# Prologue of a two-layer decoder trunk: first weight slot behind x's first tile, q made tile by tile, one mean, first bias by an fp32 product

## The chip, the cores and the metric

The kernel runs on one core of a Trainium2 chip, in one launch. Its engines are named as in the profile: PE (TensorE, with its weight loads as PEld), DVE (VectorE), ACT (ScalarE), POOL (GpSimd) and SP (SyncE, which here only issues DMAs). The metric is device time in microseconds, lower is better.

## The reference

A decoder trunk of two layers over 512 tokens of width 1024, one batch. Layer 0 mixes tokens with causal attention of 16 heads and a forget gate, layer 1 with a gated convolution of three taps. After each mixer comes a normalised residual, a gate, and a projected per-layer embedding. The part that matters here is the input of layer 0:

```python
h = rmsnorm(x, norm_pre[0])          # x * rsqrt(mean(x*x) + 1e-6) * g
proj = h @ w_in                      # q | k | v | z | f
log_f = log_sigmoid(f + b_f)
c = cumsum(log_f, axis=tokens)
logits = q k^T / sqrt(64) + c[t] - c[s], masked above the diagonal
o = softmax(logits) v
y = (o * silu(z)) @ w_out
```

## The kernel before

Everything lies transposed: features on the 128 partitions in 8 tiles (KT), tokens in the free dimension (512). The division by the root mean square is applied after the projections, as a row `rs` of factors, so products can begin before the mean is known.

An fp32 product is made of three rounded ones: each operand is split into a high part and a rest, `act_hi`/`act_lo` and `w_hi`/`w_lo`, and PE adds hi·hi, lo·hi and hi·lo in PSUM. One output tile of 128 features is a "slot" of weights, 512 KB, and 24 products of 512 columns. Slots 0 to 3 are q, k, v and z of the first pair of heads, slots 4 to 7 of the second pair, and so on. A slot's way: SP loads it into one of two raw buffers (`w_raw`), ACT casts it (`w_hi`, line 468), POOL subtracts (`w_lo`, line 410, four instructions a slot) and raises `w_ready`. The load of a slot waits until the slot two earlier has left its raw buffer (`load_slot`, line 319). SP's queue is strictly in the written order, and so are the queues of all other engines.

In the prologue ACT makes, for each tile of x, act_hi (line 485) and a square (line 490); DVE makes act_lo (729) and adds some of the squares (735); PE multiplies each tile with the forget gate's weights (1057, 1058) and takes four products with a matrix of 1/1024 (1067), which sum squares over partitions. Then q and k follow, high weights first, then low (1074 to 1078).

The forget gate's chain runs beside it: mean, `ln_ms` (496), `rs` (498), then `f_abs`, exp and ln on ACT and a running sum on DVE (`f_negc`, line 748, which raises `f_chain`). SP stores f_negc to DRAM (341) and loads it back for each head, one row spread over 128 partitions, as a bias tile in four pieces of 64, 128, 192 and 256 KB (`load_bias`, 329). POOL adds the causal mask to the four diagonal blocks (`mask`, 418).

After the prologue the work goes in turns of 16 groups. Turn 0 projects pair 0, without attention; turn m projects pair m and attends to pair m-1. In a turn, scores of 8 query blocks (line 1110) stand between the products of the four slots; DVE adds bias (764), ACT takes exp (523), DVE normalises (773), PE transposes the result (1042), in groups 3, 4, 5 and 6 for the first head. In turn 0 ACT casts slot 3 at group 5, slot 4 at group 8, and slots 5 and 6 at group 14; then its turn 1 begins with the first exp.

Of the kernel before, what the change touches and what calls it, by code (L numbers as in the profile page):

```python
# [23 lines left out]
ALU = mybir.AluOpType  # L24
ACT = mybir.ActivationFunctionType

P = 128
SEQ = 512
D = 1024
# [58 lines left out]
SUMS = {1: [0], 3: [2, 1], 5: [4]}  # L88
MEANS = {3: 3, 5: 4}
# [26 lines left out]
def trunk(nc, xT_in, pT_in, weights, f_in, b_f_in, pre_in, post_in, pe_in, taps_in, outT):  # L116
# [6 lines left out]
    with ctx:  # L123
        def sb(name, shape, dt=F32, at=ctx):
            return at.enter_context(nc.sbuf_tensor(name, shape, dt))

        def sem(name):
            return ctx.enter_context(nc.semaphore(name))
# [9 lines left out]
        future = sb("future", [P, P])  # L138
# [25 lines left out]
        x_sq = [sb(f"x_sq{k}", [P, SEQ], at=f_part) for k in range(KT)]  # L164
# [48 lines left out]
        ps_wide = ps_tr[2]  # L213
        ps_ple = [ps_sc[0], ps_sc[1], ps_tr[0], ps_tr[1]]
# [27 lines left out]
        negc_stored = sem("negc_stored")  # L242
        bias_loaded = [sem(f"bias_loaded{h}") for h in range(2)]
# [71 lines left out]
        def _(sp):  # L315
# [73 lines left out]
        def _(pool):  # L389
# [24 lines left out]
            def mask(a, h):  # L414
                pool.wait_ge(bias_loaded[h], 64 * a + 64)
                for i in range(TT):
                    diagonal = bias[h][:, i, i * P:(i + 1) * P]
                    nc.gpsimd.tensor_tensor(diagonal, diagonal, future[:], ALU.add).then_inc(bias_ready[h], 1)  # L418

            def turn(m):  # L420
                weight_lo(3 + 4 * m, 3)
                weight_lo(4 + 4 * m, 4)
                mask(m, 0)
                weight_lo(5 + 4 * m, 5)
                weight_lo(6 + 4 * m, 6)
                mask(m, 1)
# [8 lines left out]
            with pool.Fori(0, PAIRS) as m:  # L435
                turn(m)
# [24 lines left out]
        def _(act):  # L461
# [17 lines left out]

            log_exp_tables()  # L480
            act.wait_ge(g_loaded[0], 16)
            for k in range(KT):
# [7 lines left out]
                nc.scalar.activation(x_sq[k][:], xT[:, k, :], ACT.Square).then_inc(x_sq_act, 1)  # L490
            weight_hi(0, 0)
# [15 lines left out]
            weight_hi(1, 1)  # L507
# [9 lines left out]
            weight_hi(2, 2)  # L517
# [206 lines left out]
        def _(dve):  # L724
            added = 0
            for k in range(KT):
# [5 lines left out]
                for other in SUMS.get(k, []):  # L732
                    dve.wait_ge(x_sq_act, k + 1)
                    wait(dve, x_sum, added)
                    nc.vector.tensor_tensor(x_sq[k][:], x_sq[other][:], x_sq[k][:], ALU.add).then_inc(x_sum, 1)
                    added += 1
# [9 lines left out]
            dve.wait_ge(f_floor, 1)  # L746
            dve.wait_ge(f_act, 3)
            nc.vector.tensor_tensor_scan(f_negc[:], f_ln[:], f_min[:], 0.0, ALU.add, ALU.subtract).then_inc(f_chain, 1)
# [38 lines left out]
            def turn(m0, jj, project, attend):  # L787
# [11 lines left out]
                for g in range(GROUPS):  # L799
# [4 lines left out]
                    if g == 8 and project:  # L804
                        scale(1)
# [220 lines left out]
        def _(pe):  # L1026
# [22 lines left out]

            pe.wait_ge(consts, 3)  # L1050
            for _ in range(WARM):
                nc.tensor.matmul(ps_tr[1][:, 0:P], mean_f[:], mean_f[:], start=True, stop=True)

            pe.wait_ge(f_ready, 1)
            for k in range(KT):
# [6 lines left out]
                if k in MEANS:  # L1062
                    pe.wait_ge(x_sum, MEANS[k])
                elif k >= 6:
                    pe.wait_ge(x_sq_act, k + 1)
                if k in MEANS or k >= 6:
                    end = nc.tensor.matmul(ps_o[:], mean_f[:], x_sq[k][:], start=k == 3, stop=k == KT - 1)  # L1067
            end.then_inc(ms_done, 1)

            for j in range(2):  # L1070
                bank, place = ps_pj[(STEP_QKVZ + j) % 2], (SLOT_QKVZ + j) % RING
                pe.wait_ge(w_hi_done, SLOT_QKVZ + j + 1)
                for k in range(KT):
                    nc.tensor.matmul(bank[:], w_hi[place][:, k, :], act_hi[0][:, k, :], start=k == 0, stop=False)
                    nc.tensor.matmul(bank[:], w_hi[place][:, k, :], act_lo[0][:, k, :], start=False, stop=False)
                pe.wait_ge(w_ready, SLOT_QKVZ + j + 1)
                for k in range(KT):
                    end = nc.tensor.matmul(bank[:], w_lo[place][:, k, :], act_hi[0][:, k, :], start=False,
                                           stop=k == KT - 1)
                end.then_inc(pj_done, 1)  # L1080

            def turn(m0, jj, project, attend):
                b = m0 % 2
                for g in range(GROUPS):
# [8 lines left out]

# [20 lines left out]
                    if project and (m0 > 0 or j >= 2):  # L1114
# [32 lines left out]
            turn(0, 0, True, False)  # L1147
# [140 lines left out]
```

## Time and profile before

| | |
|---|---|
| median of 3 runs | 641.18 us (640.65 to 641.36) |
| profiled execution, own time | 641.69 us |
| its span, first to last instruction | 639.9 us |
| mean granted TensorE clock | 0.997 |
| PE busy | 629.9 us, 98% |
| DVE / ACT / POOL busy | 385.4 / 324.1 / 298.8 us |
| HBM | 66.23 MB read, 107 GB/s over the span |

Busy time is time in which an instruction of that engine runs. Times in the rows are counted from the start of the span. A row of the timeline has its start, its length, the engine, the line of the program, the operation, what it writes and reads, and in brackets how long its engine had been idle before it and what ended that.

### The profile page before, as it was taken

Reading aid. Unit: us, or ns where it says so; the run is one execution under the profiler, and the core shown is the slowest. Engines: PE = TensorE matmul, PEld = TensorE weight load, DVE = VectorE, ACT = ScalarE, POOL = GpSimd, SP = SyncE. Lnnn points to the kernel's source line nnn. Section 1 sums busy time; section 2 is a strip of 40 time slices with the busy share of each in tenths; the row PEclk is TensorE's granted clock in tenths of the full one; section 3 lists DMA queues with packets and bytes.
Section 4 is the critical chain, followed back from the end, with each engine's and each line's share of the span. In section 5 each row is a group of like instructions: output and inputs, shape, how many; then the busy total and the mean of one; then the engine's idle time right before and its main releaser. Section 6 shows DMA issues by size and latency. Waiting matters only on the chain.

```text
span 639.9 us, 9274 instructions
## 1 busy us (share of the span) xinstructions
PE 629.9 (98%) x2928; PEld 516.4 (81%) x2928; DVE 385.4 (60%) x776; ACT 324.1 (51%) x559; POOL 298.8 (47%) x404
## 2 busy tenths in 40 slices
PE   7999999999999999999999999999999999999997
PEld 4788888888888888888788778888888888887886
DVE  5558786787868687555969635342434243367764
ACT  7738575665657576465656532231222222466451
POOL 1776554636455455200447458546554742002470
PEclk8999999999999999999999999999999999999999
DMA  5354333433333334044102314333223232242031
GB/s 205 97 188 140 108 107 108 127 119 115 115 117 117 126 120 112 34 164 166 33 18 102 112 67 131 98 98 105 91 85 112 98 131 69 97 164 98 1 132 67
DMA packets 27161, 68.69 MB, mean 107 GB/s; under 512 B 3568, under 2 KB 10096, under 8 KB 27136
## 3 DMA queue, kind: packets, MB, share of 16 engines
q1 hardware_dynamic: 27136, 68.37, 32.4%
q8 instruction: 14, 0.23, 0.2%
q14 instruction: 11, 0.09, 0.0%
HBM read 66.23 MB, written 2.13 MB: 107 GB/s over the span
## 4 chain that ended last, share of the span: by engine, by line
PE 91%; POOL 3%; issue 2%; DVE 1%; ACT 1%; DMA 1%; SPq 0%; POOLq 0%; DVEq 0%
PE ps_pj L1033 25%; PE ps_pj L1035 25%; PE ps_pj L1034 25%; PE ps_tr L1042 3%; POOL w_lo L410 2%; PE ps_o L1143 2%; PE ps_o L1142 2%; PE ps_sc L1112 1%; PE ps_tr L1033 1%; PE ps_tr L1035 1%; PE ps_tr L1034 1%; PE ps_sc L1110 1%; PE ps_o L1067 1%; PE ps_o L1048 1%; DMA xT<-in_xT 1%
## 5 line engine op out<-in xcount | busy, mean ns | idle before, releaser
L410 POOL TENSOR_TENSOR w_lo<-w_raw,w_hi 128x256 fp32r<-128x256 f32 x316 | 241.1, 796 | 132.7 <-ACT w_hi L468 132.7
L1033 PE MATMUL ps_pj<-act_hi,w_hi 128*128 128x512 f32 (+1 forms) x728 | 288.9, 397 | 1.0 <-issue 0.2
L1035 PE MATMUL ps_pj<-act_hi,w_lo 128*128 128x512 f32 (+1 forms) x728 | 282.6, 388 | 0.0
L1034 PE MATMUL ps_pj<-act_lo,w_hi 128*128 128x512 f32 (+1 forms) x728 | 282.2, 388 | 0.0
L1033 PEld LDWEIGHTS ps_pj<-act_hi,w_hi 128*128 128x128 f32 x728 | 136.9, 188 | 29.2 <-issue 4.8
L1035 PEld LDWEIGHTS ps_pj<-act_hi,w_lo 128*128 128x128 f32 x728 | 136.7, 188 | 28.6
L1034 PEld LDWEIGHTS ps_pj<-act_lo,w_hi 128*128 128x128 f32 x728 | 137.0, 188 | 24.8 <-issue 0.7
L468 ACT CAST w_hi<-w_raw 128x1024 fp32r<-128x1024 f32 x96 | 100.6, 1048 | 88.9 <-DMA w_raw<-in_weights 66.7
L445 POOL TENSOR_TENSOR acc<-acc,sq 128x512 f32<-128x512 f32 x14 | 22.5, 1604 | 116.1 <-ACT sq L616 115.8
L418 POOL TENSOR_TENSOR bias<-bias,future 128x128 f32<-128x128 f32 x64 | 33.9, 561 | 73.2 <-DMA bias<-negc_scratch 73.2
L523 ACT ACTIVATE logit<-logit,nmax 128x128 f32<-128x128 f32 (+1 forms) x64 | 36.0, 563 | 44.7 <-DVE nmax L764 44.5
L892 DVE TENSOR_TENSOR w_lo<-w_raw,w_hi 128x1024 fp32r<-128x1024 f32 x17 | 20.8, 1226 | 26.2 <-ACT w_hi L468 26.2
L779 DVE TENSOR_TENSOR pt_lo<-ps_tr,pt_hi 128x128 fp32r<-128x128 f32 (+1 forms) x64 | 30.7, 482 | 7.7 <-ACT pt_hi L533 7.1
L764 DVE CUSTOM_DVE_ANT_0 logit<-ps_sc,bias 128x128 f32<-128x128 f32 (+1 forms) x64 | 31.2, 488 | 3.2 <-PE ps_tr L1042 1.5
L773 DVE TENSOR_SCALAR logit<-logit,rrec 128x128 f32<-128x128 f32 (+1 forms) x64 | 31.1, 485 | 2.3
L533 ACT CAST pt_hi<-ps_tr 128x128 fp32r<-128x128 f32 (+1 forms) x64 | 26.9, 424 | 6.9 <-PE ps_tr L1042 6.0
L1042 PE MATMUL ps_tr<-ident,logit 128*128 128x128 f32 x160 | 28.2, 274 | 0.5 <-DVE logit L773 0.4
L1010 DVE TENSOR_TENSOR cv_z<-ps_pj,rs 128x512 f32<-128x512 f32 x8 | 5.5, 692 | 38.0 <-PE ps_pj L1035 38.0
L1042 PEld LDWEIGHTS ps_tr<-ident,logit 128*128 128x128 f32 x160 | 20.6, 140 | 8.2 <-DVE logit L773 2.0
L825 DVE TENSOR_TENSOR q_lo<-scaled,q_hi 64x512 fp32r<-64x512 f32 x32 | 24.1, 754 | 1.9 <-ACT q_hi L563 1.5
L785 DVE TENSOR_TENSOR o_u<-ps_o,o_half 64x512 f32<-64x512 f32 x16 | 11.0, 688 | 22.7 <-ACT o_half L542 22.5
L990 DVE TENSOR_TENSOR cv_w<-ps_pj,cv_c 128x512 f32<-128x512 f32 x8 | 5.5, 692 | 31.5 <-PE ps_pj L1035 31.4
(142 smaller groups left out, 746.7 us busy)
## 6 DMA issues: line engine op xcount, KB each, us to landing
w_raw<-in_weights SPq DMA_DIRECT2D x100, 512.0 KB, 3.3
bias<-negc_scratch SPq DMA_DIRECT2D x16, 256.0 KB, 7.3
bias<-negc_scratch SPq DMA_DIRECT2D x16, 192.0 KB, 6.2
xT<-in_xT SPq DMA_DIRECT2D x8, 256.0 KB, 4.3
bias<-negc_scratch SPq DMA_DIRECT2D x16, 128.0 KB, 4.8
out<-xT SPq DMA_DIRECT2D x7, 256.0 KB, 2.2
bias<-negc_scratch SPq DMA_DIRECT2D x16, 64.0 KB, 3.6
p_in<-in_pT SPq DMA_DIRECT2D x2, 512.0 KB, 4.5
```

What stands on the lines that cost most here:

```text
L410: last = nc.gpsimd.tensor_tensor(w_lo[place % RING][:, tiles], w_raw[stream(place) % RAW][:, tiles], w_hi[place % RING][:, tiles], ALU.sub ...
L418: nc.gpsimd.tensor_tensor(diagonal, diagonal, future[:], ALU.add).then_inc(bias_ready[h], 1)
L468: nc.scalar.copy(w_hi[place % RING][:], w_raw[position % RAW][:]).then_inc(w_hi_done, 1)
L523: nc.scalar.activation(logit[b][:, 0:n], logit[b][:, 0:n], ACT.Exp, scale=-1.0, bias=nmax[:, b:b + 1], accum_out=rsum[:, b:b + 1]).then_in ...
L533: nc.scalar.copy(causal(pt_hi, i), ps_tr[n % TR_BANKS][:, 0:(i + 1) * P].rearrange("p (k c) -> p k c", c=P)).then_inc(pt_hi_done, 1)
L764: nc.vector.tensor_tensor_reduce(out=logit[b][:, 0:n], in0=ps_sc[u % 2][:, 0:n], in1=bias[h][:, i, 0:n], scale=-1.0, scalar=3e38, op0=ALU. ...
L773: nc.vector.tensor_scalar(logit[b][:, 0:n], logit[b][:, 0:n], rrec[:, b:b + 1], None, ALU.mult).then_inc(prob_ready, 1)
L779: nc.vector.tensor_tensor(causal(pt_lo, i), ps_tr[n % TR_BANKS][:, 0:(i + 1) * P].rearrange("p (k c) -> p k c", c=P), causal(pt_hi, i), AL ...
L1033: nc.tensor.matmul(out, w_h, a[0][:, k, tokens], start=k == first, stop=False)
L1034: nc.tensor.matmul(out, w_h, a[1][:, k, tokens], start=False, stop=False)
L1035: end = nc.tensor.matmul(out, w_l, a[0][:, k, tokens], start=False, stop=k == last)
L1042: last = nc.tensor.transpose(ps_tr[n % TR_BANKS][:, t * P:(t + 1) * P], tile, ident[:])
```

## The change

- SP loads slot 0 right behind x's first tile, ahead of the other seven; slot 1 comes behind x. DVE casts slot 0 itself, ACT casts slots 1 and 2 where it had cast 0 and 1 and, later, 2.
- PE makes q's high products tile by tile between the forget gate's, then all of k's, then one mean, then the low halves of q and k. v and z of the first pair are written out in the same way, high half first, with the transposes of v between z's halves.
- ACT squares tiles 0 to 3 between the casts and tiles 4 to 7 behind them, into PSUM; DVE adds all seven into `x_acc`; one product with 1/1024 takes the place of four.
- The first head's bias isn't loaded from DRAM: PE multiplies a row of 1/1024 with f_negc's row in fp32, and DVE multiplies by 1024 and adds the mask, for four blocks. The tile of the mask grows from 128x128 to 128x512. DVE scales k before the running sum.
- SP loads only the second head's first bias, and does that ahead of slot 4.

```diff
-SUMS = {1: [0], 3: [2, 1], 5: [4]}
-MEANS = {3: 3, 5: 4}
+SQUARES_AT = {0: [0], 2: [1], 4: [2], 6: [3]}
+SUMS_AT = {4: [1], 6: [2], 7: [3, 4, 5, 6, 7]}
+SQUARE_BANKS = 4
...
                 if k == 0:
                     sp.dma_start(g_pre[:], pre_in).then_inc(g_loaded[0], 16)
                     sp.dma_start(f_raw[:], f_in).then_inc(f_loaded, 16)
+                    load_slot(0, 0)
+            load_slot(1, 1)
             sp.dma_start(b_f[:], b_f_in).then_inc(g_loaded[1], 16)
-            for slot in range(4):
-                load_slot(slot, slot)
+            load_slot(2, 2)
+            load_slot(3, 3)
...
+            load_bias(0, 1)
             load_slot(4, 4)
-            load_bias(0, 0)
             load_slot(5, 5)
             load_slot(6, 6)
-            load_bias(0, 1)
...
+            def x_square(n):
+                out = x_acc if n == 0 else ps_square[(n - 1) % SQUARE_BANKS]
+
+                wait(act, x_sum, n - SQUARE_BANKS)
+                nc.scalar.activation(out[:], xT[:, n, :], ACT.Square).then_inc(x_sq_act, 1)
...
-            weight_hi(0, 0)
+                for n in SQUARES_AT.get(k, []):
+                    x_square(n)
+            act.wait_ge(w_hi_done, 1)
+            weight_hi(1, 1)
+            for n in range(4, KT):
+                x_square(n)
...
+                if k == 0:
+
+                    dve.wait_ge(w_loaded[0], 16)
+                    nc.vector.tensor_copy(w_hi[0][:], w_raw[0][:]).then_inc(w_hi_done, 1)
...
+            def first_bias():
+
+                dve.wait_ge(consts, 5)
+                dve.wait_ge(negc_wide, 1)
+                for i in range(TT):
+                    n = (i + 1) * P
+                    nc.vector.scalar_tensor_tensor(bias[0][:, i, 0:n], ps_negc[:, 0:n], float(D), mask[:, SEQ - n:SEQ],
+                                                   ALU.mult, ALU.add).then_inc(bias_ready[0], 1)
...
+                    if g == 4 and not attend:
+                        scale(1)
+                        forget_sums()
+                    if g == 11 and not attend:
+                        first_bias()
...
+                first_hi(0, [k])
+            first_hi(1, range(KT))
+            pe.wait_ge(x_sum, KT - 1)
+            nc.tensor.matmul(ps_o[:], mean_f[:], x_acc[:], start=True, stop=True).then_inc(ms_done, 1)
+            first_lo(0)
+            first_lo(1)
+
+            pe.wait_ge(pj_free[0], 1)
+            first_hi(2, range(KT))
+            pe.wait_ge(f_chain, 1)
+            nc.tensor.matmul(ps_negc[:], mean_f[0:1, :], f_negc[0:1, :], start=True, stop=True).then_inc(negc_wide, 1)
+            first_lo(2)
+            pe.wait_ge(pj_free[1], 1)
+            first_hi(3, range(KT))
+            pe.wait_ge(pj_free[0], 2)
+            transposes(USE_V, [scaled[0][:, t * P:(t + 1) * P] for t in range(TT)])
+            first_lo(3)
```

`first_hi(j, ks)` waits for the cast of slot j and adds hi·hi and lo·hi of the tiles ks; `first_lo(j)` waits for slot j's `w_ready` and adds the eight hi·lo products.

On SP, from the load of slots 2 and 3 on, before the change:

```order
L321 DMA w_raw<-in_weights 128x1024 [waits w_ready] x2
L341 DMA negc_scratch<-f_abs 16x512 [waits f_chain]
L321 DMA w_raw<-in_weights 128x1024 [waits w_ready,negc_stored]
L329 DMA bias<-negc_scratch 128x128
L329 DMA bias<-negc_scratch 128x256
L329 DMA bias<-negc_scratch 128x384
L329 DMA bias<-negc_scratch 128x512
L321 DMA w_raw<-in_weights 128x1024 [waits w_ready] x2
```

And after it, from the same place (f_abs is the tile that holds f_negc):

```order
L325 DMA w_raw<-in_weights 128x1024 [waits w_ready] x2
L347 DMA negc_scratch<-f_abs 16x512 [waits f_chain]
L333 DMA bias<-negc_scratch 128x128 [waits negc_stored]
L333 DMA bias<-negc_scratch 128x256
L333 DMA bias<-negc_scratch 128x384
L333 DMA bias<-negc_scratch 128x512
L325 DMA w_raw<-in_weights 128x1024 [waits w_ready] x3
```

Slot 4, the single load between the store and the biases, has moved behind the four bias loads; the biases are now head 1's, and slots 4, 5 and 6 follow each other.

On PE, the end of the loop over x's tiles before the change, the last tile and the step to q:

```order
L1067 MATMUL ps_o<-x_sq,mean_f 128x512 [waits x_sq_act]
L1057 MATMUL ps_sc<-act_hi,f_w 64x512 [waits act_ready]
L1058 MATMUL ps_sc<-act_lo,f_w 64x512
L1067 MATMUL ps_o<-x_sq,mean_f 128x512 [waits x_sq_act]
L1074 MATMUL ps_pj<-act_hi,w_hi 128x512 [waits w_hi_done]
L1075 MATMUL ps_pj<-act_lo,w_hi 128x512
```

After it, the first tile of the loop, and further down the mean between k's high half and q's low half:

```order
L1113 MATMUL ps_sc<-act_hi,f_w 64x512 [waits act_ready,f_ready]
L1114 MATMUL ps_sc<-act_lo,f_w 64x512
L1095 MATMUL ps_pj<-act_hi,w_hi 128x512 [waits w_hi_done]
L1096 MATMUL ps_pj<-act_lo,w_hi 128x512
...
L1121 MATMUL ps_o<-x_acc,mean_f 128x512 [waits x_sum]
L1102 MATMUL ps_pj<-act_hi,w_lo 128x512 [waits w_ready]
L1102 MATMUL ps_pj<-act_hi,w_lo 128x512 x7
```

The products of q stand inside the loop now, and the only mean stands behind k's 16 high products.

On DVE, behind the prologue's first cast, after the change:

```order
L767 TENSOR_SCALAR f_min<-f_x,b_f 16x512 [waits f_scaled,g_loaded1]
L830 SCALAR_TENSOR_TENSOR scaled<-ps_pj,rs 128x512 [waits pj_done] x2
L772 SCALAR_TENSOR_TENSOR f_abs<-f_ln,f_min 16x512 [waits f_act,f_floor]
L864 TENSOR_TENSOR q_lo<-scaled,q_hi 64x512 [waits q_hi_done]
...
L872 TENSOR_TENSOR k_st<-scaled,k_st 64x512 [waits k_hi_done] x2
L781 SCALAR_TENSOR_TENSOR bias<-ps_tr,mask 128x128 [waits negc_wide,consts]
...
L830 SCALAR_TENSOR_TENSOR scaled<-ps_pj,rs 128x512 [waits pj_done,q_lo_done]
```

The two scalings, of q and k, stand ahead of the running sum (line 772), where before the sum was first; and the first head's bias stands ahead of the scaling of v.

## Rows read from the trace of the kernel before

**Rows 1.** The page: span, and each engine's busy time.
```profile
span 639.9 us, 9274 instructions
PE 629.9 (98%) x2928; PEld 516.4 (81%) x2928; DVE 385.4 (60%) x776; ACT 324.1 (51%) x559; POOL 298.8 (47%) x404
```

**Rows 2.** Chain of waits, prologue: start, length, what the end waited for.
```profile
7.70 0.52 ACT x_sq L490
...
12.87 0.43 PE ps_sc L1057
...
16.93 0.23 PE ps_sc L1057
...
17.39 0.87 PE ps_o L1067 x2
```

**Rows 3.** Windows: busy time of each engine, then granted clock, DMA share, GB/s.
```profile
6.00:11.00 5.00, 2.72 (x8) 0.76 (x8) 4.04 (x7) 5.00 (x9) 0.00 (x0) 1.00 1.03 395
11.00:15.00 4.00, 3.93 (x7) 1.86 (x8) 3.27 (x6) 3.82 (x7) 0.04 (x1) 0.57 0.12 50
...
20.00:50.00 30.00, 30.00 (x141) 24.87 (x140) 16.88 (x36) 17.32 (x30) 23.95 (x33) 1.00 0.47 157
```

**Rows 4.** Timeline, x's tiles on ACT and DVE.
```profile
5.84 0.72 ACT L485 ACTIVATE act_hi<-xT,g_pre 128x512 fp32r<-128x512 f32 x1 [0.24 <-DMA xT<-in_xT]
12.66 0.70 ACT L485 ACTIVATE act_hi<-xT,g_pre 128x512 fp32r<-128x512 f32 x1
12.86 1.41 DVE L729 SCALAR_TENSOR_TENSOR act_lo<-xT,g_pre,act_hi 128x512 fp32r<-128x512 f32 x2
```

**Rows 5.** Timeline, ends of the forget gate's chain.
```profile
18.29 0.60 ACT L496 ACTIVATE ln_ms<-ps_o 128x512 f32<-128x512 f32 x1 [0.28 <-PE ps_o L1067]
22.54 1.38 DVE L748 TENSOR_TENSOR_SCAN f_abs<-f_ln,f_min 16x512 f32<-16x512 f32 x1 [1.68 <-ACT f_ln L515]
```

**Rows 6.** Timeline of PE: slot 4's first product, first and fourth transposes of turn 1.
```profile
40.50 0.44 PE L1033 MATMUL ps_pj<-act_hi,w_hi 128*128 128x512 f32 x1
45.27 0.27 PE L1042 MATMUL ps_tr<-ident,logit 128*128 128x128 f32 x1
51.14 0.66 PE L1042 MATMUL ps_tr<-ident,logit 128*128 128x128 f32 x4 [0.42 <-DVE logit L773]
```

**Rows 7.** Timeline and page: casts of q and k, k's rest, a bias pass.
```profile
24.70 2.52 ACT L563 CAST q_hi<-scaled 64x512 fp32r<-64x512 f32 x4
31.11 1.25 ACT L569 CAST k_st<-scaled 64x512 fp32r<-64x512 f32 x2 [2.12 <-DVE scaled L796]
32.39 1.39 DVE L833 TENSOR_TENSOR k_st<-scaled,k_st 64x512 fp32r<-64x512 f32 x2 [1.32 <-ACT k_st L569]
L764 DVE CUSTOM_DVE_ANT_0 logit<-ps_sc,bias 128x128 f32<-128x128 f32 (+1 forms) x64 | 31.2, 488 | 3.2 <-PE ps_tr L1042 1.5
```

**Rows 8.** DMA issues: SP's issue of four biases, then count, size, us to landing.
```profile
29.81 1.86 SPq L329 DMA_DIRECT2D bias<-negc_scratch  x4
w_raw<-in_weights SPq DMA_DIRECT2D x1, 512.0 KB, 8.0
w_raw<-in_weights SPq DMA_DIRECT2D x100, 512.0 KB, 3.3
bias<-negc_scratch SPq DMA_DIRECT2D x16, 256.0 KB, 7.3
negc_scratch<-f_abs SPq DMA_DIRECT2D x1, 32.0 KB, 4.5
out<-xT SPq DMA_DIRECT2D x2, 128.0 KB, 1.7
```

**Rows 9.** Timeline: slot 4's subtraction, slot 6's cast, first normalising.
```profile
33.90 2.82 POOL L410 TENSOR_TENSOR w_lo<-w_raw,w_hi 128x256 fp32r<-128x256 f32 x4 [1.56 <-ACT w_hi L468]
41.63 1.05 ACT L468 CAST w_hi<-w_raw 128x1024 fp32r<-128x1024 f32 x1 [0.22 <-DMA w_raw<-in_weights]
43.31 0.40 DVE L773 TENSOR_SCALAR logit<-logit,rrec 128x128 f32<-128x128 f32 x1
```

More of the change, by code:

```diff
@@ L137, in trunk @@
         ident = sb("ident", [P, P])
-        future = sb("future", [P, P])
+        mask = sb("mask", [P, SEQ])
         mean_f = sb("mean_f", [P, P])
@@ L163, in trunk @@
         f_negc = f_abs
-        x_sq = [sb(f"x_sq{k}", [P, SEQ], at=f_part) for k in range(KT)]
+        x_acc = sb("x_acc", [P, SEQ], at=f_part)
         f_part.close()
@@ L213, in trunk @@
         ps_wide = ps_tr[2]
+        ps_square = [ps_sc[1]] + ps_tr
+        ps_negc = ps_tr[1]
         ps_ple = [ps_sc[0], ps_sc[1], ps_tr[0], ps_tr[1]]
@@ L434, in _ @@
                 weight_lo(slot, slot)
-            with pool.Fori(0, PAIRS) as m:
+            for slot in range(3, 6):
+                weight_lo(slot, slot)
+            mask_rows(0, 1)
+            weight_lo(6, 6)
+            with pool.Fori(1, PAIRS) as m:
                 turn(m)
@@ L724, in _ @@
         def _(dve):
-            added = 0
             for k in range(KT):
@@ L731, in _ @@
                                                ).then_inc(act_ready, 1)
[L732 to L736, printed above, removed]
+                if k == 0:
+                    dve.wait_ge(w_loaded[0], 16)
+                    nc.vector.tensor_copy(w_hi[0][:], w_raw[0][:]).then_inc(w_hi_done, 1)
+                for n in SUMS_AT.get(k, []):
+                    dve.wait_ge(x_sq_act, n + 1)
+                    wait(dve, x_sum, n - 1)
+                    nc.vector.tensor_tensor(x_acc[:], ps_square[(n - 1) % SQUARE_BANKS][:], x_acc[:], ALU.add
+                                            ).then_inc(x_sum, 1)
             dve.wait_ge(f_half_done, 1)
@@ L1048, in norm_mean, with first_hi, first_lo @@
                 nc.tensor.matmul(ps_o[:], mean_f[:], acc[:], start=True, stop=True).then_inc(ms_done, 1)
+            def first_hi(j, ks):
+                pe.wait_ge(w_hi_done, SLOT_QKVZ + j + 1)
+                for k in ks:
+                    w = w_hi[(SLOT_QKVZ + j) % RING][:, k, :]
+                    bank = ps_pj[(STEP_QKVZ + j) % 2]
+                    nc.tensor.matmul(bank[:], w, act_hi[0][:, k, :], start=k == 0, stop=False)
+                    nc.tensor.matmul(bank[:], w, act_lo[0][:, k, :], start=False, stop=False)
+            def first_lo(j):
+                pe.wait_ge(w_ready, SLOT_QKVZ + j + 1)
+                for k in range(KT):
+                    end = nc.tensor.matmul(ps_pj[(STEP_QKVZ + j) % 2][:], w_lo[(SLOT_QKVZ + j) % RING][:, k, :],
+                                           act_hi[0][:, k, :], start=False, stop=k == KT - 1)
+                end.then_inc(pj_done, 1)
             pe.wait_ge(consts, 3)
             for _ in range(WARM):
-                nc.tensor.matmul(ps_tr[1][:, 0:P], mean_f[:], mean_f[:], start=True, stop=True)
+                nc.tensor.matmul(ps_pj[1][:, 0:P], mean_f[:], mean_f[:], start=True, stop=True)
             pe.wait_ge(f_ready, 1)
@@ L1061, in _ @@
                     end.then_inc(f_done, 1)
[L1062 to L1080, printed above, removed]
+                first_hi(0, [k])
[14 more added lines that the diff above has]
+            first_lo(3)
             def turn(m0, jj, project, attend):
@@ L1113, in turn @@
                                          start=False, stop=True).then_inc(sc_done, 1)
-                    if project and (m0 > 0 or j >= 2):
+                    if project:
                         if g % 4 == 0:
```

31 lines of the change are left out of this document (16 added, 15 removed).

## The prediction

> **What bounds the kernel now.** The page comes first: TensorE (PE) is busy for 629.9 of 639.9 us [rows 1], so the change can only gain or lose what PE idles or runs at half speed in the prologue, and every stall it adds there stays to the end unless a later stall takes it up. The chain of waits says where PE's time goes before q: the last of four means ends at 17.39 + 0.87 = 18.26, and a product of 512 columns takes 0.43 us per step at one time and 0.23 at another [rows 2]. The windows explain that: between 6 and 11 us PE is busy for 2.72 of 5 us, with 8 products, and after it the granted clock averages 0.57 for 4 us, that is, mostly the 1.2 GHz level; 4 x 0.43 = 1.7 us are lost [rows 3]. From 20 to 50 us PE has no gap at all [rows 3], and the one wait after it, up to the loop over the turns, is 0.42 us ahead of the four transposes at 51.14 [rows 6]. So what counts is one date: when PE reaches those transposes (T3 below), 51.14 now. What comes behind repeats turn by turn, with every engine shifted alike.
>
> **x, the casts and the mean.** The first weight slot (512 KB) goes ahead of seven tiles of x. The loads run at 395 GB/s [rows 3], so x's second tile comes 1.33 us later: 5.84 [rows 4] becomes 7.2. No delay at all is the other bound. An act_hi and a square on ACT now take (12.66 - 5.84) / 6 = 1.14 us [rows 4], of which the square is 0.52 [rows 2] and the act_hi 0.62; but only 3 squares instead of 6 stand between tiles 1 and 7: the last act_hi starts at 7.2 + 6 x 0.62 + 3 x 0.52 = 12.5, against 12.66 [rows 4]. The late slot costs what the moved squares save. DVE is last: tile 4's act_hi ends at about 10.3, and behind it stand act_lo 4, a sum, act_lo 5, act_lo 6, a sum and act_lo 7, six at 0.70 [rows 4] plus hand-offs: 14.7, against 12.86 + 1.41 = 14.27. (DVE's cast of slot 0 lies before tile 1 and is hidden there; should slot 0 land 1 us later than 6.5, the chain shifts by about 0.6.)
>
> PE does four products a tile and keeps up at 0.23 each, so q's and k's high halves end at 14.7 + 0.9 + 16 x 0.23 = 19.3. The one mean adds 0.87: 20.2, against 18.26. PE has done 32 products of q and k by then that it did not have before, but the mean, on which the forget gate hangs, is 2 us later. This holds if the clock stays high; PE has 12 products instead of 8 between 6 and 11 us, which speaks for it.
>
> **The forget gate and what PE could reach.** From the mean's end to the scan's end it takes 22.54 + 1.38 - 18.26 = 5.66 us now [rows 5], with one weight cast inside, as after the change. That puts the scan's end at 25.9; on DVE the scaling of k (ready at 20.2 + 16 x 0.23 = 23.9, 0.70 long) stands ahead of the scan: 26.1, against 23.92. PE meanwhile does v's high half (27.6), the fp32 product (as a mean, 0.87: 28.5), v's low half (30.3) and z's high half (34.0). The transposes of v wait for DVE, which has the first bias in front: ACT's table load ends about 25.9, then q's casts 2.52, a weight cast 1.05, k's casts 1.25; then DVE's k_lo 1.39, four biases at the 0.49 of a pass over the scores [rows 7, 9], and the scaling 0.70, as an act_lo: 34.8. PE waits 0.8, transposes (0.5), ends z's low half at 37.1 and could start slot 4 at 37.3, where it now starts at 40.50 [rows 6]. With nothing else late the change would gain 3.2 us.
>
> **Slot 4 is what is late next.** SP's queue now holds: store negc, wait for it, four bias loads of head 1, then slot 4. Before, slot 4 stood ahead of the biases. The store is alone in the queue now; alone, 128 KB of output take 1.7 us, and behind a weight load the store itself took 4.5 [rows 8]. I take 2.0, nearer to the first, since the weight load ahead of it is gone: landed at 26.1 + 0.1 + 2.0 = 28.2, with bounds 27.9 and 30.7. Issuing the four bias loads takes 1.86 [rows 8], so slot 4 is issued at 30.1. A weight load issued right behind four bias loads took 8.0 us to land, against 3.3 for an ordinary one, and a bias load of 256 KB, the fourth of each burst, takes 7.3 in the median of 16 [rows 8]. [...] Slot 4 lands at 38.1. ACT's cast (1.05) and POOL's subtraction (2.82) [rows 9] make it usable at 42.1. PE, there at 37.3, waits 4.8 us. This wait also covers the 0.8 us wait for v and any small slip of PE before it.
>
> The Trainium skill (DMA: Bandwidth & Descriptors, Specifications) says that transfers of 512 B and more reach line rate, and the bias rows are 512 to 2048 B per partition. By that rule the biases would be gone in under 2 us and slot 4 would hardly be late: rival 1 below. This trace disagrees, with 7.3 us for 256 KB.
>
> Behind slot 4 comes slot 6, which needs its raw buffer: issued at 42.1, landed 3.3 later at 45.4, cast by 46.5. ACT does this cast ahead of the first softmax, as now: there the cast ends at 41.63 + 1.05 = 42.68 and the first scores are normalised at 43.31 + 0.40 = 43.71 [rows 9], so 1.1 later with hand-offs. The first transposes (T0) can start at 47.6. PE itself needs 45.27 - 40.50 = 4.77 from slot 4 to T0 [rows 6]: 46.9 at full clock. After 4.8 us of idleness I expect the lower clock level again, with the same 1.7 us of loss: 48.6. From T0 to T3 it is 51.14 - 45.27 = 5.87 now, 0.42 of it waiting; without that wait 5.45. T3 = 48.6 + 5.45 = 54.05, which is 2.9 us later than now.
>
> **Sum.** The profiled execution took 641.69 us (span 639.9, 1.8 around it), 0.5 above the median of 641.18. 641.69 + 2.9 = 644.6, and against the median 644.1, which is my forecast. The edits in POOL (first head's mask pass dropped, loop peeled) cost nothing: POOL waits for weights there anyway.
>
> **Bounds.** No clock loss in the wait: T0 at 47.6, -1.0. Store at 1.7: -0.3. No delay of x: -0.4. Store at 4.5: +2.5. Low clock in the q loop: up to +1.7 through the mean. The forecast's own range is 642.6 to 646.5.
>
> **Rivals.**
> 1. The biases don't hold up slot 4, because head 1's rows are fetched at the rate of weight loads. Then slot 4 lands 3.3 us after its issue plus a little, at 34.0, is usable at 38.0, PE waits 0.7 and keeps its clock; slot 6 gives T0 at 38.0 + 3.3 + 1.05 + 1.1 = 43.5, T3 = 48.9, 2.2 us earlier: 639.0. It decides at a landing 6.1 us after issue instead of 8.0: then T0 is at 45.7 and T3 stays at 51.14. For it: in the prologue of now the bursts share the queue with weight loads, and the burst of the changed kernel has none ahead. Against it: the median of 16 loads, most of them in later turns, is as slow. Chance 0.11.
> 2. The scan is earlier and the load a bit quicker, so that the loss and the gain cancel: it needs slot 4 at about 36.2, 1.9 earlier than I have it, with no clock loss. 640.0 to 642.4. For it: the bounds on x and the store together give 0.7. Chance 0.13.
> 3. The clock falls early: PE has more products per tile, but from 6 to 8.7 us it waits for x's second tile. If it falls as it does now (0.57 over 4 us), the mean ends up to 1.7 us later, and everything that hangs on the scan with it: 645.8. Chance 0.2 within the forecast's case.
> 4. The store is as slow as now (4.5) and the clock falls as well: over 646.5. Chance 0.08.
>
> The forecast's case has what is left, 0.68. Range for 8 in 10: 641.0 to 646.6, which leaves out most of rival 1 and rival 4. 0.2%, 1.3 us, is about what a measurement of this kernel can tell from no change. Faster by more (under 639.9): 0.11; within it (to 642.5): 0.14; slower: 0.75.
>
> **What will show it.** The mean's product on PE near 20 us, ms to scan 5.7 to 6 us, the scan's end near 26; slot 4's cast on ACT waiting for its load until 38; PE's longest idle time ahead of the first product of slot 4, ended by POOL's w_lo, 4 to 5 us; granted clock under 1 just behind it; ACT waiting for slot 6 near 45; T3 near 54. The forecast is wrong if slot 4's raw tile lands within 6 us of its issue, or if the scan ends before 24.

## The result, and the profile after

| | before | after |
|---|---|---|
| median of 5 runs each, same chip | 640.68 us (639.08 to 641.36) | 647.55 us (645.42 to 648.62) |
| ratio of the times | | 1.0091 [1.0068, 1.0114] |
| profiled execution, own time | 641.69 us | 647.61 us |
| its span | 639.9 us | 645.6 us |

The changed kernel is slower, as forecast, but by 6.9 us between the medians where 2.9 were worked out; 647.55 lies above the forecast's range. The page says that PE still bounds it [rows 1]: the span grew by 5.7, PE's busy time by 1.5, so 4.2 us are new idleness.

```profile
PE 631.4 (98%) x2924; PEld 518.1 (80%) x2924; DVE 390.0 (60%) x784; ACT 323.0 (50%) x558; POOL 297.7 (46%) x400
```

The timeline of the changed kernel, the rows in the order in which the prediction comes to them: x's second tile on ACT, slot 0's cast, PE's products with the first tile (forget gate, then q), the last act_lo, the mean, the running sum, then SP's four biases, v's transposes, slot 4 (cast, first product), slot 6's cast, the first and fourth transposes of turn 1.

```profile
8.65 1.35 ACT L501 ACTIVATE act_hi<-xT,g_pre 128x512 fp32r<-128x512 f32 x2 [2.71 <-DMA xT<-in_xT]
8.00 0.69 DVE L753 CAST w_hi<-w_raw 128x1024 fp32r<-128x1024 f32 x1 [2.83 <-DMA w_raw<-in_weights]
6.40 0.77 PE L1113 MATMUL ps_sc<-act_hi,f_w 128*64 128x512 f32 x1
8.75 0.50 PE L1095 MATMUL ps_pj<-act_hi,w_hi 128*128 128x512 f32 x1 [1.15 <-DVE w_hi L753]
15.03 0.73 DVE L747 SCALAR_TENSOR_TENSOR act_lo<-xT,g_pre,act_hi 128x512 fp32r<-128x512 f32 x1
...
21.93 1.02 PE L1121 MATMUL ps_o<-x_acc,mean_f 128*128 128x512 f32 x2
27.27 1.35 DVE L772 TENSOR_TENSOR_SCAN f_abs<-f_ln,f_min 16x512 f32<-16x512 f32 x1
...
30.24 1.75 SPq L333 DMA_DIRECT2D bias<-negc_scratch  x4
...
37.89 0.65 PE L1081 MATMUL ps_tr<-ident,scaled 128*128 128x128 f32 x4 [0.93 <-DVE scaled L830]
40.82 1.04 ACT L478 CAST w_hi<-w_raw 128x1024 fp32r<-128x1024 f32 x1 [7.63 <-DMA w_raw<-in_weights]
44.77 0.50 PE L1072 MATMUL ps_pj<-act_hi,w_hi 128*128 128x512 f32 x1 [4.20 <-POOL w_lo L416]
48.11 1.05 ACT L478 CAST w_hi<-w_raw 128x1024 fp32r<-128x1024 f32 x1 [4.75 <-DMA w_raw<-in_weights]
...
51.17 0.27 PE L1081 MATMUL ps_tr<-ident,logit 128*128 128x128 f32 x1
56.45 0.60 PE L1081 MATMUL ps_tr<-ident,logit 128*128 128x128 f32 x4
```

Against [rows 6], the first transposes moved from 45.27 to 51.17 and the fourth from 51.14 to 56.45, 5.3 us. That is nearly the whole 5.7 of the span, so the loss of this execution is made ahead of these transposes. PE's longest wait is the one ahead of slot 4, ended by POOL's w_lo. The chain of waits of the changed kernel (start, length, what) tells why it is late:

```profile
28.65 1.57 DMA negc_scratch<-f_abs
...
32.04 8.76 DMA w_raw<-in_weights
...
41.94 2.78 POOL w_lo L416 x4
```

The store, then the issue of four biases, then 8.76 us for one slot of weights, its cast and its subtraction. The windows (columns as in [rows 3]; the third number from the end is the granted clock, 1.00 for 2.4 GHz and 0.50 for 1.2 GHz) show a low clock in two places:

```profile
6.00:11.00 5.00, 3.13 (x12) 1.66 (x12) 2.11 (x3) 2.35 (x4) 0.28 (x1) 1.00 0.99 365
11.00:15.00 4.00, 4.00 (x12) 2.62 (x11) 3.83 (x6) 4.00 (x8) 0.00 (x0) 0.57 0.27 109
...
45.00:49.00 4.00, 4.00 (x13) 3.20 (x13) 0.42 (x3) 0.89 (x1) 4.00 (x8) 0.57 0.57 155
```

The clock is granted at 0.57 on the mean both behind the wait for slot 4, as forecast, and in the loop over x, as rival 3 had it. In the loop, from 11 to 15 us, PE is busy without a gap and makes 12 products in 4 us.

### The profile page after: what moved, and what is told of

Its sections match the earlier page's. It is cut to its first block, busy times and chain, and to the rows that moved or that the text cites. A ratio compares the mean times of both kernels' runs of the same rounds, so it can differ in the third digit from the quotient of the medians.

```text
span 645.6 us, 9269 instructions
## 1 busy us (share of the span) xinstructions
PE 631.4 (98%) x2924; PEld 518.1 (80%) x2924; DVE 390.0 (60%) x784; ACT 323.0 (50%) x558; POOL 297.7 (46%) x400
## 4 chain that ended last, share of the span: by engine, by line
PE 92%; DMA 3%; DVE 2%; issue 1%; ACT 1%; SPq 1%; POOL 0%; DVEq 0%; ACTq 0%
PE ps_pj L1072 25%; PE ps_pj L1074 25%; PE ps_pj L1073 25%; PE ps_tr L1081 3%; PE ps_o L1196 2%; PE ps_o L1195 1%; PE ps_sc L1165 1%; PE ps_tr L1072 1%; PE ps_tr L1074 1%; PE ps_tr L1073 1%; DMA w_raw<-in_weights 1%; PE ps_sc L1163 1%; DMA xT<-in_xT 1%; PE ps_o L1087 1%; PE ps_pj L1095 1%
## 5 line engine op out<-in xcount | busy, mean ns | idle before, releaser
L1072 PE MATMUL ps_pj<-act_hi,w_hi 128*128 128x512 f32 (+1 forms) x712 | 283.2, 398 | 5.2 <-POOL w_lo L416 4.2
L1074 PE MATMUL ps_pj<-act_hi,w_lo 128*128 128x512 f32 (+1 forms) x712 | 276.9, 389 | 0.0
L1073 PE MATMUL ps_pj<-act_lo,w_hi 128*128 128x512 f32 (+1 forms) x712 | 276.7, 389 | 0.0
L1072 PEld LDWEIGHTS ps_pj<-act_hi,w_hi 128*128 128x128 f32 x712 | 134.2, 189 | 32.9 <-issue 4.8
L1074 PEld LDWEIGHTS ps_pj<-act_hi,w_lo 128*128 128x128 f32 x712 | 134.1, 188 | 28.0
L1073 PEld LDWEIGHTS ps_pj<-act_lo,w_hi 128*128 128x128 f32 x712 | 134.3, 189 | 24.5 <-issue 0.7
L424 POOL TENSOR_TENSOR bias<-bias,mask 128x128 f32<-128x128 f32 x60 | 32.1, 565 | 68.0 <-DMA bias<-negc_scratch 68.0
L807 DVE TENSOR_SCALAR logit<-logit,rrec 128x128 f32<-128x128 f32 (+1 forms) x64 | 32.4, 507 | 2.3
L864 DVE TENSOR_TENSOR q_lo<-scaled,q_hi 64x512 fp32r<-64x512 f32 x32 | 22.1, 689 | 1.6 <-ACT q_hi L582 1.1
```

The lines of the kernel that those rows point to most:

```text
L424: nc.gpsimd.tensor_tensor(diagonal, diagonal, future, ALU.add).then_inc(bias_ready[h], 1)
L807: nc.vector.tensor_scalar(logit[b][:, 0:n], logit[b][:, 0:n], rrec[:, b:b + 1], None, ALU.mult).then_inc(prob_ready, 1)
L1072: nc.tensor.matmul(out, w_h, a[0][:, k, tokens], start=k == first, stop=False)
L1073: nc.tensor.matmul(out, w_h, a[1][:, k, tokens], start=False, stop=False)
L1074: end = nc.tensor.matmul(out, w_l, a[0][:, k, tokens], start=False, stop=k == last)
```

## The experiments

Each kernel was timed beside the kernel before, on one chip for all kernels of a batch; the median of before was 640.15 us in the first batch (the first four below), 640.36 in the second, 640.67 in the third and 640.33 beside the last kernel.

**Slot 4 ahead of the biases.** One line of the change taken back.

```diff
-            load_bias(0, 1)
             load_slot(4, 4)
+            load_bias(0, 1)
```

> The changed kernel with one thing undone: SP loads slot 4 ahead of the four bias loads of head 1 instead of behind them. Theory (the biases hold up slot 4): slot 4 lands near 33.5 us instead of 40.8, PE reaches its first product near 40.4 and no longer waits 4.2 us, the clock stays high there, slot 6 lands near 43.5, and the fourth transposes of turn 1 come near 51.2 instead of 56.6. The time falls by about 5 us to about that of before, ratio 0.998 to 1.002. Rival (the late scan and the slow clock in the loop over x carry the loss, the order of the queue hardly matters): the ratio stays at 1.006 or more.

Measured: 639.99 us (12 runs), ratio 1.000 [0.9987, 1.0014]; the loss is gone. In the timeline slot 4 is issued at 27.71, is cast at 30.96, and PE starts on it at 37.86 with no wait in the row; the fourth transposes are at 48.26, 2.9 ahead of before.

```profile
27.71 0.33 SPq L325 DMA_DIRECT2D w_raw<-in_weights  x1
30.96 1.05 ACT L478 CAST w_hi<-w_raw 128x1024 fp32r<-128x1024 f32 x1 [0.31 <-DMA w_raw<-in_weights]
37.86 0.44 PE L1072 MATMUL ps_pj<-act_hi,w_hi 128*128 128x512 f32 x1
48.26 0.66 PE L1081 MATMUL ps_tr<-ident,logit 128*128 128x128 f32 x4 [0.16 <-DVE logit L807]
```

Slot 4 landed within 3.3 us of its issue here, against 8.76: the four biases ahead of it in SP's queue are the cause. The front of the change brings 2.9 us at the fourth transposes, though nothing of it is left in the median; the span of this execution is 638.1, 1.8 under that of before, since 1.1 us are given back behind the prologue.

**The same order in the kernel before.** Nothing of the change but its order on SP.

```diff
-            load_slot(4, 4)
             load_bias(0, 0)
+            load_slot(4, 4)
```

> The kernel before with one part of the change alone: slot 4 is loaded behind head 0's four bias loads instead of ahead of them. Theory (the biases hold up slot 4): it lands 10 us after the store, near 39.4, is usable near 43.4, PE waits about 3 us ahead of slot 4 where it had no wait, the clock falls behind the wait, and the kernel gets slower by 3 to 4.5 us, ratio 1.005 to 1.007. Rival (the order matters only because the scan is late in the changed kernel): at most 1 us, ratio under 1.002.

Measured: 648.46 us (647.19 to 650.34, 5 runs), ratio 1.0129 [1.0112, 1.0147], more than expected. The profiled execution is the longest of the five.

```profile
29.50 1.75 SPq L329 DMA_DIRECT2D bias<-negc_scratch  x4
39.89 1.05 ACT L468 CAST w_hi<-w_raw 128x1024 fp32r<-128x1024 f32 x1 [7.45 <-DMA w_raw<-in_weights]
43.84 0.50 PE L1033 MATMUL ps_pj<-act_hi,w_hi 128*128 128x512 f32 x1 [3.02 <-POOL w_lo L410]
...
44.19 1.85 SPq L329 DMA_DIRECT2D bias<-negc_scratch  x4
55.47 1.05 ACT L468 CAST w_hi<-w_raw 128x1024 fp32r<-128x1024 f32 x1 [4.96 <-DMA w_raw<-in_weights]
...
58.34 0.66 PE L1042 MATMUL ps_tr<-ident,logit 128*128 128x128 f32 x4 [2.61 <-DVE logit L773]
```

The order alone makes slot 4 late. The kernel before also has a second burst of biases, now issued at 44.19, and slot 7 behind it meets the same delay: ACT stands 4.96 us for its cast, with the exp of the fourth scores behind it, and PE waits again at 58.34. The changed kernel has one burst fewer there, and its slot 7 lands 3.6 us after its issue.

**Small products in the loop over x.** Five products of 128 columns, written to a bank of PSUM that is free there and whose result isn't used, so that PE is not idle while x's second tile is late.

```diff
             for k in range(KT):
...
+                if k == 0:
+                    keep_clock(ps_pj[1], 3)
                 first_hi(0, [k])
+                if k == 0:
+                    keep_clock(ps_pj[1], 2)
```

> The changed kernel with five small extra products (128x128, result unused) in PE's two idle gaps of the loop over x, three behind the first forget-gate products and two behind q's first products. Theory (the low clock from 11 to 14.4 us made the mean late, and with it the scan, the store and slot 4): the clock stays at its high level, the mean's product starts 1.0 to 1.7 us earlier than 21.9, slot 4 is usable that much earlier, and the time falls by 1.0 to 1.7 us against the changed kernel, ratio to before 1.006 to 1.0075. Rival (the clock falls whatever stands in these gaps, or x's loads set the pace): the mean stays at 21.9 and the time at ratio 1.009.

Measured: 645.02 us (644.36 to 645.93), ratio 1.0078 [1.0063, 1.0093]. The window of the loop and the fourth transposes:

```profile
11.00:15.00 4.00, 4.00 (x19) 2.52 (x17) 4.00 (x7) 4.00 (x8) 0.36 (x1) 1.00 0.11 42
```
```profile
54.13 0.60 PE L1081 MATMUL ps_tr<-ident,logit 128*128 128x128 f32 x4
```

No low clock in the loop, and the fourth transposes come 2.3 earlier than in the profiled execution of the changed kernel. But x's second tile also came earlier here, at 7.42 instead of 8.65, so this run alone does not divide the two.

**Small products in the wait for slot 4.** Ten, ahead of that wait.

```diff
+                        if m0 == 1 and g == 0:
+                            keep_clock(ps_tr[2], 10)
                         if g % 4 == 0:
```

> The changed kernel with ten small extra products (128x128, about 3.7 us, result unused) on PE ahead of its wait for slot 4, inside the 4.2 us in which it idles. Theory (the clock that falls behind this wait costs time of its own): the clock stays high from 45 to 48.6, the first transposes come at about 50.1, when their data is ready, instead of 51.3, and the time falls by about 1.2 us, ratio to before about 1.007. Rival (the first transposes wait for slot 6 and the softmax anyway, so the clock there is hidden): no change, 1.009.

Measured: 644.75 us (644.11 to 644.95, 5 runs), ratio 1.0071 [1.0058, 1.0084], the forecast ratio, but the trace doesn't show the edit as its reason. The window from 43 to 47 and PE's rows:

```profile
43.00:47.00 4.00, 4.00 (x14) 3.18 (x13) 0.43 (x3) 1.18 (x2) 3.96 (x9) 0.57 0.59 186
```
```profile
38.21 2.45 PE L1112 MATMUL ps_tr<-mean_f 128*128 128x128 f32 x20
42.55 0.50 PE L1072 MATMUL ps_pj<-act_hi,w_hi 128*128 128x512 f32 x1 [1.89 <-POOL w_lo L416]
```

The small products fill 2.45 us, not 3.7, so 1.89 of waiting stay, and the clock falls all the same. In this execution there was no low clock in the loop over x, where nothing was edited; hence the next run. The five executions say something about the rival, though: in two of them the mean granted clock was 1.000, which leaves no room for a low clock behind the wait (4 us at 0.57 take 0.003 off the mean of this run), and they took 644.11 and 644.95 us where the other three, at 0.997, took 644.73 to 644.90. A low clock there costs nothing that shows in these five.

**The changed kernel again**, on another chip.

> The changed kernel itself, once more, beside the other kernels of this batch. Theory (when x's second tile lands differs from execution to execution, and the lower clock in the loop over x comes only where it lands late): some executions near 645.0, with that tile landed by about 7.5 and no low clock in the loop, others near 647.5, with the tile after 8.3 and the low clock; the profiled one shows one of the two pairs, not a mixture. Rival (both belong to the kernel in every execution): 647 to 648 throughout, tile after 8.3, low clock between 11 and 14.5.

Measured: 645.91 us (644.31 to 647.06, 6 runs), ratio 1.0077 [1.006, 1.0095]. Profiled was the longest of them, 647.06. Its timeline, and one window:

```profile
8.10 1.33 ACT L501 ACTIVATE act_hi<-xT,g_pre 128x512 fp32r<-128x512 f32 x2 [2.21 <-DMA xT<-in_xT]
6.29 0.45 PE L1113 MATMUL ps_sc<-act_hi,f_w 128*64 128x512 f32 x1
8.21 0.51 PE L1095 MATMUL ps_pj<-act_hi,w_hi 128*128 128x512 f32 x1 [1.23 <-DVE w_hi L753]
25.20 1.37 DVE L772 TENSOR_TENSOR_SCAN f_abs<-f_ln,f_min 16x512 f32<-16x512 f32 x1
42.75 0.79 PE L1072 MATMUL ps_pj<-act_hi,w_hi 128*128 128x512 f32 x1 [4.28 <-POOL w_lo L416]
...
54.41 0.60 PE L1081 MATMUL ps_tr<-ident,logit 128*128 128x128 f32 x4
...
250.57 2.63 DVE L881 SCALAR_TENSOR_TENSOR o_u<-o_u,z_silu 128x512 f32<-128x512 f32 x1
255.67 0.44 PE L1163 MATMUL ps_sc<-k_st,q_hi 128*128 128x384 f32 x1 [1.43 <-DVE nmax L798]
...
260.74 0.66 PE L1081 MATMUL ps_tr<-ident,logit 128*128 128x128 f32 x4
```
```profile
11.00:15.00 4.00, 4.00 (x19) 2.75 (x18) 4.00 (x7) 4.00 (x8) 0.00 (x0) 1.00 0.26 104
```

So the tile at 8.10 went with a full clock and the tile at 8.65 with a low one: two executions of one kernel, 2.0 us apart at the fourth transposes. PE stood idle for as long in both: 1.15 and 0.72 us ahead of the first products of q and of the second tile with the low clock, 1.23 and 0.72 without. Another difference lies earlier: the first tile's products took 0.77 and 0.63 us in the first execution and 0.45 and 0.40 in this one, so in the first the clock was still low there. Which of the two decides, the tile or this start, these two executions can't tell.

The theory's pair (tile by about 7.5, time near 645.0) did not come as named: the clock stayed high at 8.10, and this execution lost 1.8 us more behind the prologue (span 645.0, 5.1 over before; fourth transposes 54.41, 3.3 over). That loss has one place. From the fourth transposes of one turn to those of the next it takes 29.72 us six times over in this execution, and 28.01 the seventh time, up to 260.74; in the profiled before the seventh takes 25.97. Ahead of it one pass of DVE (line 881) took 2.63 us, against 0.70 before, and PE waited in what followed. The rival, 647 to 648 throughout, is out.

**Two slots ahead of x's second tile**, the delay doubled: slot 1's load moves up behind slot 0's.

```diff
                     load_slot(0, 0)
-            load_slot(1, 1)
+                    load_slot(1, 1)
```

> Doubles the suspected cost: slots 0 and 1 both ahead of x's second tile, 512 KB more at 395 GB/s, so that this tile lands 1.3 us later than with one slot, at 8.7 or more. Theory (a late tile leaves PE idle, the clock falls in the loop behind it): low clock in every execution, the mean at 21.5 or later, the running sum's end at 28.3 or later, 647.5 to 649. Rival (the lower clock has nothing to do with the late tile): 1.3 us more than an execution without the low clock, 646.3, and the low clock in some executions only.

Measured: 649.11 us (648.68 to 649.72), ratio 1.0133 [1.0111, 1.0155]; the mean granted clock was 0.992 in all four executions.

```profile
6.00:11.00 5.00, 1.71 (x8) 0.78 (x7) 1.36 (x2) 1.42 (x3) 0.24 (x1) 0.85 1.02 380
11.00:15.00 4.00, 3.85 (x9) 2.50 (x10) 3.62 (x7) 4.00 (x8) 0.00 (x0) 0.50 0.19 72
```
```profile
9.58 1.39 ACT L501 ACTIVATE act_hi<-xT,g_pre 128x512 fp32r<-128x512 f32 x2 [3.69 <-DMA xT<-in_xT]
29.00 1.37 DVE L772 TENSOR_TENSOR_SCAN f_abs<-f_ln,f_min 16x512 f32<-16x512 f32 x1
```

As the theory had it: with two slots ahead the tile comes at 9.58 in the profiled execution, PE stands idle for 1.46 and 1.98 us, and the clock is low from before 11 us on; the mean clock says the same of the other three. The running sum ends at 30.37, 3.8 later than in the repeat above, for a tile 1.48 later; with the low clock the delay costs more than double.

**Slot 4 first, with the small products in the loop**: the edits of the first and third kernels together.

> Slot 4 ahead of head 1's biases, as before, and the five small products on a spare bank in the first tile's gap. Theory (with both losses gone only the front of the change is left, and the low clock is what spreads the runs of slot 4 first): fourth transposes near 48.3, 2.9 earlier than before, some of it given back in later turns, 639.0 to 640.2, all executions within 1 us. Rival (what comes after the prologue sets the time, whatever the prologue does): 640.0, spread as wide as without the small products, 3 us.

Measured: 641.3 us (639.95 to 645.66, 12 runs), ratio 1.0016 [0.9996, 1.0036]. A miss: neither the gain nor the narrow spread came, although the fourth transposes were at 48.23 and the clock at 1.000 in the profiled execution. Nor is the low clock what spreads these runs: the nine with a mean clock of 0.999 or more reach from 639.95 to 642.62. What does stays open; the pass of DVE named above, 1.54 us long here, is one candidate.

**No bias load in the prologue.** Head 1's first bias is made as head 0's is, and slot 4 is loaded ahead of the store.

```diff
-            load_bias(0, 1)
-            load_slot(4, 4)
...
+            load_slot(4, 4)
             sp.wait_ge(f_chain, 1)
...
+            nc.tensor.matmul(ps_tr[2][:], second[0:HEADS, :], f_negc[:], start=True, stop=True).then_inc(negc_wide, 1)
             first_lo(2)
...
                         scale(2)
+                        if not attend:
+                            first_bias(1)
```

> The second head's first bias is made as the first one's, by a second fp32 product and four passes of DVE, so that nothing but the store stands in SP's queue near slot 4, which is loaded ahead of the store. Theory (biases in the queue were the whole of the late slots; PE is then without gaps to the first transposes): slots 4, 5 and 6 each land 3 to 4.5 us after their issue; PE has 0.87 us more to do and DVE 2.0; fourth transposes at 48.3 + 0.9 = 49.2, time 640.5 to 641.2 with slot 4 first at 640.0 to 640.2 beside it. Rival (DVE's four passes more stand ahead of v's scaling or z's and PE waits for them): 642 or more, with a wait for DVE ahead of the transposes of v or behind.

Measured: 639.59 us (12 runs), ratio 0.9982 [0.9967, 0.9996]. Once more:

> The kernel without a bias load in the prologue, once more, since its interval reached to 0.9996. Theory (it is faster, by what the prologue gains): ratio 0.997 to 0.999 again, no low clock in the profiled execution, fourth transposes near 46 to 49. Rival (no difference that can be measured): 1.000, some executions with a low clock in the loop over x.

Measured: 638.92 us (12 runs), ratio 0.9974 [0.9957, 0.999]. This version beats both kernels. Windows and timeline of the second profile: 0.06 us of idleness on PE from 20 to 50, and the fourth transposes 3.1 ahead of before.

```profile
20.00:50.00 30.00, 29.94 (x136) 23.17 (x135) 22.48 (x50) 21.44 (x37) 19.87 (x25) 1.00 0.36 117
```
```profile
48.05 0.60 PE L1086 MATMUL ps_tr<-ident,logit 128*128 128x128 f32 x4
```

The expected date of 49.2 was too late: the second product of 0.87 us takes the place of the wait for DVE ahead of v's transposes, which was 0.93. These start at 35.45 here and, with slot 4 first, at 35.34.

**Slot 0 behind x's fourth tile**, on top of the last version.

```diff
                 if k == 0:
...
-                    load_slot(0, 0)
+                if k == 3:
+                    load_slot(0, 0)
...
-                first_hi(0, [k])
+                if k >= 3:
+                    first_hi(0, range(4) if k == 3 else [k])
+                else:
+                    keep_clock(ps_pj[1], 4)
```

> Built on the kernel without a bias load in the prologue: slot 0 is loaded behind x's fourth tile instead of its first, DVE casts it behind the fourth act_lo, PE makes q's first four tiles there in one go, and small products on a spare bank stand in its place before. Theory (slot 0 ahead of x costs what x's tiles come late): x's second tile on ACT at 5.9 as before the change, last act_lo 0.6 earlier than 13.82, the mean 0.4 to 0.6 earlier than 19.26, fourth transposes and time as much earlier, 639.1 where the other is at 639.6. Rival (PE's products of q, which now come later, or the later tiles of x, which wait for the same bytes, set the mean): mean at 19.3 or later, time the same or up to 1 us longer.

Measured: 639.79 us (12 runs), ratio 0.9988 [0.9973, 1.0002], where the version above was at 638.92 beside it.

```profile
5.95 1.32 ACT L505 ACTIVATE act_hi<-xT,g_pre 128x512 fp32r<-128x512 f32 x2
...
9.16 0.69 DVE L757 CAST w_hi<-w_raw 128x1024 fp32r<-128x1024 f32 x1
11.03 0.40 PE L1101 MATMUL ps_pj<-act_hi,w_hi 128*128 128x512 f32 x1
...
20.19 1.02 PE L1134 MATMUL ps_o<-x_acc,mean_f 128*128 128x512 f32 x2
```

The second tile is back at 5.95, yet the mean starts at 20.19 instead of 19.49. The small products themselves are in the way: q begins at 11.03, though its weights were cast at 9.85, since PE was busy with them. So once more with one small product a tile:

```diff
-                    keep_clock(ps_pj[1], 4)
+                    keep_clock(ps_pj[1], 1)
```

> Slot 0 behind x's fourth tile as in the run before, with one small product a tile instead of four: in that run PE had no idle time in the loop and began q at 11.03, though slot 0's cast ended at 9.85, so that the small products, 0.2 us each, may themselves have made the mean late. Theory (they did, and an earlier tile is worth its 0.6): q begins at 10.0 to 10.2, the mean at 19.0 to 19.3, earlier than 19.49, and 638.4 to 639.0. Rival (q's later start costs what the earlier tile gains): q begins near 10.1 but PE is then in the 32 products without a gap, the mean at 19.3 to 19.6, the time the same as with slot 0 in front, 638.9 to 639.6. Third: with so few products the clock falls in the loop, the mean after 20.5, 640.5 or more.

Measured: 639.57 us (12 runs), ratio 0.999 [0.9975, 1.0006].

```profile
10.03 0.50 PE L1101 MATMUL ps_pj<-act_hi,w_hi 128*128 128x512 f32 x1 [0.37 <-DVE w_hi L757]
...
19.31 1.02 PE L1134 MATMUL ps_o<-x_acc,mean_f 128*128 128x512 f32 x2
```

Now q begins at 10.03 and the mean at 19.31, within the 19.26 to 19.49 of the two profiles with slot 0 in front: the rival held. q's later start costs what the earlier tile gains, and by these three profiles slot 0 ahead of x is no loss by itself, as long as the clock does not fall.

## Why the prediction was right in its sign and short in its size

**What was right.** PE as the bound; slot 4 as what is late next; its cause, the four biases ahead of it (shown by taking that order back, and by giving it to the kernel before); ACT waiting for slot 6; the low clock behind the wait. Rival 1 needed slot 4 within 6.1 us of its issue, and it took 8.76. The trace disagrees again with what the Trainium skill (DMA: Bandwidth & Descriptors, Specifications) states, line rate from 512 B on. Bias loads with rows of that size and above took 7.4 us for 256 KB, behind the smaller ones of their burst, and weights 3.4 for 512 KB:

```profile
w_raw<-in_weights SPq DMA_DIRECT2D x100, 512.0 KB, 3.4
bias<-negc_scratch SPq DMA_DIRECT2D x15, 256.0 KB, 7.4
```

**Step by step**, predicted, then the two profiled executions of the changed kernel (first; repeat):

| | predicted | first | repeat |
|---|---|---|---|
| x's second tile on ACT | 7.2 | 8.65 | 8.10 |
| low clock in the loop over x | no (rival 3) | yes | no |
| running sum ends | 26.1 | 28.62 | 26.57 |
| store landed | 28.2 | 30.22 | 28.18 |
| slot 4, from issue to landing | 8.0 | 8.76 | 8.78 |
| PE starts slot 4 | 42.1 | 44.77 | 42.75 |
| PE waits ahead of it | 4.8 | 4.20 | 4.28 |
| first transposes | 48.6 | 51.17 | 49.13 |
| fourth transposes | 54.05 | 56.45 | 54.41 |

In the repeat every step from the running sum on lies within 0.8 us. In the first execution everything from the mean on is about 2 us later.

The forecast gave a time over 646.5 a chance of 0.08, by way of a slow store. The time came out there, but the store was fast (1.57 us): rival 4 did not hold, and the time is that long for the reasons below.

**Where it failed.** Three terms of the sum were mis-sized.

1. "x's second tile comes 1.33 us later." In the two profiled executions of the changed kernel it came 2.8 and 2.3 later than in [rows 4], and in six experiments with the same loads ahead of it, 1.2 to 2.1. The step charged slot 0's bytes by the mean rate, which would have it landed at 6.5; DVE's cast of it began at 8.00, and the tile followed 0.65 behind. So it is slot 0 that is late, and why its 512 KB take that long there was not settled. The step also held that 12 products instead of 8 between 6 and 11 us speak for a high clock. There were 12 in the first execution, and the clock fell; 11 in the repeat, and it did not. The low clock goes with the tile: the seven executions with slot 0 alone in front and the tile at 8.10 or earlier went through the loop at full clock (two of them with small products there), and those with the tile at 8.65 and at 9.58 did not. Doubling the delay brought it every time. That a tile at 8.65 is late enough for it rests on one execution, which also began with a lower clock. (The kernel before is another case: with the tile at 5.84, and at 6.01 in the second experiment, whose front is the same, its clock fell in both profiled executions, with 8 and with 12 products between 6 and 11 us.) Rival 3 gave the price rightly (up to 1.7 through the mean; 2.0 between the two executions, the later tile included) and was given 0.2.

2. "641.69 + 2.9 = 644.6, and against the median 644.1." The sum stood on one profiled execution of before, whose loop over x had the low clock [rows 3]. Beside the experiments the kernel before ran 80 times: in 59 of these the mean granted clock was 0.999 or more, with a median of 640.14 us, and in 21 it was lower, as in the profiled one (0.997), with 641.98. So before mostly does not pay those 1.7 us, and a change that saves them mostly saves nothing. A date of the changed kernel worked out in full should have kept its 644.6, and the loss against the usual before is 644.6 - 640.14 = 4.5, not 2.9. This is also most of why slot 4 first, 2.9 ahead of the profiled before at the fourth transposes, is no faster in the median: 1.8 of the 2.9 are the difference between these two medians, and 1.1 are given back behind the prologue. No trace of before at a full clock was taken, so this point rests on clocks and times; the second experiment's trace, with the same front, again has 0.57 between 11 and 15 us.

3. "What comes behind repeats turn by turn, with every engine shifted alike." In the first execution that held (5.3 at the fourth transposes, 5.7 in the span). In the repeat it did not: 3.3, then 5.1. The turns do repeat, at 29.72 us in both, up to the last one. In the thirteen profiled executions, all kernels together, the stretch between the last two fourth transposes takes 25.9 to 26.1 us where the pass of line 881 in it takes 0.69 to 0.79, 26.2 where it takes 0.82 and 1.10, 26.5 to 26.7 where it takes 1.15 to 1.54, and 28.0 where it takes 2.63. The length of that turn goes with this pass; why the pass is long in one execution and not in another was not settled.

The low clock behind the wait for slot 4, charged with 1.0 in the bounds, came, but the five executions with small products in that wait don't show that it costs anything (644.11 and 644.95 without it, 644.73 to 644.90 with it).

The slot's 8.76 us instead of 8.0 cost 0.8; the store, landed 1.57 us after its issue instead of 2.0, gave 0.4 back.

## What to carry to other kernels

In a queue that runs in the written order, price a load by what stands ahead of it, and put the loads that the bound engine waits for ahead of slow ones; small bias loads are not cheap because they are small. Before adding a saving to a median, ask whether the stall that it removes is in most executions or only in the profiled one. A wait on the bound engine can cost more than its length, since the clock may fall behind it: in the loop over x 1.48 us cost 3.8, while behind the wait for slot 4 the low clock cost nothing that shows.

## What the runs showed of the hardware

- The landing of the same transfer varies: x's second tile, behind the same loads, was taken up by ACT between 7.07 and 8.65 us in the eight profiled executions with slot 0 alone in front of it.
- A pass of DVE with both inputs in SBUF (line 881) took 2.63 us at 250.57 where the eight of the run with small products in the loop average 0.71. POOL's subtractions, eight passes of 0.70 from 247.03 to 252.65, ran beside it, and it ended 0.55 us behind the last of them. The Trainium skill (SBUF — State Buffer, Who interferes with whom) says that such a pass and a reading instruction of GpSimd lock each other out for a whole instruction. The trace fits in kind, though 1.9 us more is the length of nearly three of POOL's passes. In that execution four of the eight passes of this line took 0.96 to 2.63. The cause was not tested apart.
- Filling 2.45 us of the wait for slot 4 left 1.89, and in the profiled execution the clock fell behind it as it did behind 4.20; in two of the five executions the mean clock was 1.000.
- A later load of SP's queue can land first: in the trace of the kernel before, slot 6's load, issued at 36.75, took 4.9 us, and the 64 KB of bias issued 0.37 behind it took 4.2, so they landed 0.25 earlier.
